# An encoder layer in split float32: one product in whole float32, and the first chunks and slices in halves

## What was changed

- U's first half (`("U", 0, 0)` and `("U", 0, 1)`, four chunks, eight slices) is computed by one float32 matmul per slice from the raw chunks and `at_whole`, a float32 copy of the transpose. These four chunks are split no more, and take no slot of `w_hi`. ScalarE copies each half of the transpose out of the bank and makes `at_hi` from the copy; `at_lo` is made from it too. U's second half is computed as before.
- The first two chunks are loaded and split in halves of 512 columns: the first halves of both, then slices 1 to 3, then the second halves.
- Slices 0 to 3 are split in two halves of 512 tokens each; before, slice 1 alone was. The keys take slice after slice, both chunks within each.
- The first values wait for chunk 3 only at their fifth slice (chunk 2 at the start); before, for both at the start. The same holds for all values.
- The tables of splits, `HIGHS` and `LOWS`, have new numbers throughout (left out).

```diff
+WHOLE = range(FIRST["U", 0, 0], FIRST["U", 0, 0] + 4)
+SPLIT = [j for j in range(N_CHUNKS) if j not in WHOLE]
...
+            def load_part(j, n):
+                done = part_in[j] if n == 0 else raw_in[j]
+                sp.dma_start(w_raw[j][:, half(n)], stream[j][:, half(n)]).then_inc(done, 16)
...
             sp.dma_start(x_first[:], x_first_in).then_inc(x_turn_in[0], 16)
-            load_chunk(0)
-            load_turned(1)
-            load_chunk(1)
-            for k in range(2, KT):
+            for j in range(2):
+                load_part(j, 0)
+            for k in range(1, 4):
+                load_turned(k)
+            for j in range(2):
+                load_part(j, 1)
+            for k in range(4, KT):
                 load_turned(k)
             load_pairs(0)
...
# ScalarE (VectorE alike, with part_lo and turned_lo_in_halves)
-            turned_hi(0)
-            chunk_in_pieces(0)
...
-            chunk_in_pieces(1)
+            turned_hi_in_halves(0)
+            part_hi(0, 0)
+            part_hi(1, 0)
+            for k in range(1, 4):
+                turned_hi_in_halves(k)
+            part_hi(0, 1)
+            part_hi(1, 1)
             made[0] = 2
-            for k in range(KT):
-                if k > 1:
-                    turned_hi(k)
-                highs("turned", k)
+            for k in range(4, KT):
+                turned_hi(k)
+                highs("turned", k - 4)
...
                 elif kind == "AT":
                     act.wait_ge(at_done, c + 1)
-                    nc.scalar.copy(at_hi[:, 4 * c:4 * c + 4, :], tiles(bank(c))).then_inc(at_hid, 1)
+                    part = (slice(None), slice(4 * c, 4 * c + 4), slice(None))
+                    nc.scalar.copy(at_whole[part], tiles(bank(c))).then_inc(at_copied, 1)
+                    act.wait_ge(at_copied, c + 1)
+                    nc.scalar.copy(at_hi[part], at_whole[part]).then_inc(at_hid, 1)
...
# TensorE
+            def whole_columns(s, out_ap, a):
+                for q in range(COUNT[s]):
+                    j = FIRST[s] + q
+                    pe.wait_ge(raw_in[SLOT[j]], 16 * slot_loads(j))
+                    for i in range(2):
+                        k = 2 * (COUNT[s] * s[2] + q) + i
+                        ins = nc.tensor.matmul(out_ap, a[:, k, :], w_raw[SLOT[j]][:, half(i)], start=k == 0,
+                                               stop=k == KT - 1)
+                    ins.then_inc(chunk_done, 1)
...
-                for k, c in [(0, 0), (1, 0), (0, 1), (1, 1)] + [(k, c) for k in range(2, KT) for c in range(2)]:
+                for k, c in [(k, c) for k in range(KT) for c in range(2)]:
...
             def values(s):
-                halves_of_k = [chunk(FIRST[s[0], s[1], 0] + q, 2 * P) for q in range(2)]
+                halves_of_k = [chunk(FIRST[s[0], s[1], 0] + q, 2 * P, waits=q == 0) for q in range(2)]
...
                     for k in range(KT):
+                        if i == 0 and k == 4:
+                            chunk(FIRST[s[0], s[1], 0] + 1, 2 * P)
...
+                elif kind == "U" and c == 0:
+                    pe.wait_ge(at_copied, 2)
+                    whole_columns(s, turn_bank(TURN["U", c]), at_whole)
                 elif kind == "U":
                     pe.wait_ge(at_lod, 2)
                     columns(s, turn_bank(TURN["U", c]), at_hi, at_lo)
```

More of the change, by code:

```diff
@@ L204, in raw_slots, with splits @@
     return slots, frees
+WHOLE = range(FIRST["U", 0, 0], FIRST["U", 0, 0] + 4)
+SPLIT = [j for j in range(N_CHUNKS) if j not in WHOLE]
+def splits(n):
+    return sum(j < n for j in SPLIT)
 def hi_slots():
@@ L210, in hi_slots @@
     for j in range(N_CHUNKS):
-        at = j if j < HI_SLOTS else min(held, key=lambda r: ENDS[held[r]])
+        if j in WHOLE:
+            slots.append(0)
+            frees.append(0)
+            continue
+        at = len(held) if len(held) < HI_SLOTS else min(held, key=lambda r: ENDS[held[r]])
         frees.append(ENDS[held[at]] if at in held else 0)
@@ L232 @@
 HIGHS = {
-    "turned": (2, 2, 2, 2, 2, 2, 2, 2), "squares": (3, 4, 4, 4, 4, 4, 4, 4), "roots": (4, 5, 5, 6, 8),
[37 rows of a table removed]
+    "turned": (2, 2, 2, 2), "squares": (2, 4, 4, 4, 4, 4, 4, 4), "roots": (4, 5, 5, 5, 6), ("Q", 0, 0): (6, 8),
[39 rows of a table added]
+LOWS = {
+    "turned": (2, 2, 2, 4), "folds": (4, 4, 4), "roots": (5, 5, 5, 6, 6), ("Q", 0, 0): (7, 8), ("AT", 0): (8, 8),
[40 rows of a table added]
     ("PG", 0, 0): (146, 147), ("PG", 0, 1): (148, 148), ("PG", 1, 0): (148, 148), ("PG", 1, 1): (148, 148),
     ("PG", 2, 0): (148, 148)}
-LOWS = {
-    "turned": (2, 2, 2, 2, 2, 2, 2, 4), "folds": (4, 4, 4), "roots": (5, 5, 5, 7, 7), ("Q", 0, 0): (7, 7),
[42 rows of a table removed]
 def slot_loads(j):
@@ L383, in encoder_layer @@
         at_hi = place("at_hi", 160 * K, [P, KT, P], F32R)
+        at_whole = place("at_whole", 176 * K, [P, KT, P])
         at_lo = place("at_lo", 164 * K, [P, KT, P], F32R)
@@ L490, in encoder_layer @@
         bias_in = [sem(f"bias_in{n}") for n in range(2)]
+        part_in = [sem(f"part_in{j}") for j in range(2)]
         raw_in = [sem(f"raw_in{r}") for r in range(RAW_SLOTS + MORE_SLOTS)]
@@ L517, in encoder_layer @@
         at_done, at_hid, at_lod = sem("at_done"), sem("at_hid"), sem("at_lod")
+        at_copied = sem("at_copied")
         chan_hid, chan_lod, ut_done, ut_hid = sem("chan_hid"), sem("chan_lod"), sem("ut_done"), sem("ut_hid")
@@ L777, in his_until @@
             def his_until(n):
-                for i in range(made[0], min(n, N_CHUNKS)):
+                for i in [j for j in SPLIT if made[0] <= j < n]:
                     act.wait_ge(raw_in[SLOT[i]], 16 * slot_loads(i))
@@ L820, in values_hi, with part_hi, turned_hi_in_halves @@
                 ins.then_inc(v_his, 1)
-            def chunk_in_pieces(j):
-                act.wait_ge(raw_in[j], 16)
-                nc.scalar.copy(w_hi_buf[j][:, 0:2 * P], w_raw[j][:, 0:2 * P]).then_inc(first_hi, 1)
-                nc.scalar.copy(w_hi_buf[j][:, 2 * P:CHUNK], w_raw[j][:, 2 * P:CHUNK]).then_inc(w_hi, 1)
+            def part_hi(j, n):
+                act.wait_ge(part_in[j] if n == 0 else raw_in[j], 16)
+                nc.scalar.copy(w_hi_buf[j][:, half(n)], w_raw[j][:, half(n)]).then_inc(first_hi if n == 0 else w_hi, 1)
+            def turned_hi_in_halves(k):
+                act.wait_ge(x_turn_in[k], 16)
+                for tt, done in ((slice(0, 4), early_hi), (slice(4, TT), h_his)):
+                    nc.scalar.activation(h_hi[:, tt, k, :], tiles(x_raw[k])[:, tt, :], ACT.Copy, scale=gain_dims[:, k:k + 1])\
+                        .then_inc(done, 1)
             act.wait_ge(pool_ready, 2)
             nc.scalar.copy(r_sum[:, 0:1], neg_halves[:, 0:1])
-            turned_hi(0)
-            chunk_in_pieces(0)
-            act.wait_ge(x_turn_in[1], 16)
-            for n, (tt, done) in enumerate(((slice(0, 4), early_hi), (slice(4, TT), h_his))):
-                nc.scalar.activation(h_hi[:, tt, 1, :], tiles(x_raw[1])[:, tt, :], ACT.Copy, scale=gain_dims[:, 1:2])\
-                    .then_inc(done, 1)
-            chunk_in_pieces(1)
+            turned_hi_in_halves(0)
[5 more added lines that the diff above has]
+            part_hi(1, 1)
             made[0] = 2
-            for k in range(KT):
-                if k > 1:
-                    turned_hi(k)
-                highs("turned", k)
+            for k in range(4, KT):
+                turned_hi(k)
+                highs("turned", k - 4)
             for m in range(TT):
@@ L961, in los_until @@
             def los_until(n):
-                for i in range(made[0], min(n, N_CHUNKS)):
-                    dve.wait_ge(w_hi, i + 1)
+                for i in [j for j in SPLIT if made[0] <= j < n]:
+                    dve.wait_ge(w_hi, splits(i) + 1)
                     lo_part(w_lo_buf[SLOT[i]][:], w_raw[SLOT[i]][:], w_hi_buf[HI_SLOT[i]][:]).then_inc(w_lo, 1)
@@ L1044, in queries, with part_lo, turned_lo_in_halves @@
                                                ALU.mult, ALU.mult).then_inc(turn_read, 1)
-            def chunk_in_pieces(j):
-                for cols, his, done in ((slice(0, 2 * P), first_hi, first_lo), (slice(2 * P, CHUNK), w_hi, w_lo)):
-                    dve.wait_ge(his, j + 1)
-                    lo_part(w_lo_buf[j][:, cols], w_raw[j][:, cols], w_hi_buf[j][:, cols]).then_inc(done, 1)
+            def part_lo(j, n):
+                his, done = ((first_hi, first_lo), (w_hi, w_lo))[n]
+                dve.wait_ge(his, j + 1)
+                lo_part(w_lo_buf[j][:, half(n)], w_raw[j][:, half(n)], w_hi_buf[j][:, half(n)]).then_inc(done, 1)
+            def turned_lo_in_halves(k):
+                for tt, his, done in ((slice(0, 4), early_hi, early_lo), (slice(4, TT), h_his, h_los)):
+                    dve.wait_ge(his, k + 1)
+                    nc.vector.scalar_tensor_tensor(h_lo[:, tt, k, :], tiles(x_raw[k])[:, tt, :], gain_dims[:, k:k + 1],
```

(44 more changed lines are left out.)

## The computation

```python
h = rmsnorm(x, g_mix)                       # x: (1, 1024, 1024)
u_f, q, k, v = split(h @ w_in)              # w_in: (1024, 4096)
y_f = real(fft2(u_f by groups of 128, ortho)) @ w_fourier_out
y_a = headwise_rmsnorm(diff_attention(q, k, v)) * (1 - lambda_init) @ w_attn_out
gates = sigmoid(h @ w_branch_gate + b)
x += (gates[0] * y_f + gates[1] * y_a) @ w_o
x += (silu(rmsnorm(x) @ w_ffn_gate) * (rmsnorm(x) @ w_ffn_up)) @ w_ffn_down
x += sigmoid(rmsnorm(x) @ w_ple_gate) * (p @ w_ple_proj)
return rmsnorm(x, g_final)
```

## Where the time went without the edit

| what | before |
| --- | --- |
| median of 3 executions | 445.83 us (444.38 to 446.3) |
| the profiled execution: time, span | 444.14 us, 441.9 us |
| spans of the 8 cores | 438.8 to 441.9 us |
| PE / PEld busy | 424.3 us (96%) / 363.4 us (82%) |
| DVE / ACT busy | 318.3 us (72%) / 258.8 us (59%) |
| granted TensorE clock | 0.994 to 0.998 |
| chain that ended last | PE 82%, DVE 6%, DMA 6%, ACT 2% |
| read from HBM | 91.04 MB |

### Profiler output for the unedited kernel

How to read it: one execution, slowest core, us unless ns; L and a number is a source line. 1 busy time by engine, 2 the same in 40 slices (tenths; PEclk the granted TensorE clock), 3 DMA queues, 4 the chain that set the end, 5 groups by cost and what they waited for, 6 DMA issues and landing times.

```text
span 441.9 us, 6455 instructions; the slowest of 8 cores (438.8 to 441.9 us)
## 1 busy us (share of the span) xinstructions
PE 424.3 (96%) x2418; PEld 363.4 (82%) x2418; DVE 318.3 (72%) x434; ACT 258.8 (59%) x362; POOL 26.8 (6%) x48
## 2 busy tenths in 40 slices
PE   6899989999999999999999999998999999999993
PEld 5689867898778899988998889996778888888783
DVE  3647799988787546156442575658999889799994
ACT  4666577778744334233322336277787966976793
POOL 0004000040001000010000100011002000000011
PEclk9999999999999999999999999999999999999998
DMA  7999578999991010310103113997999999999941
GB/s 219 314 337 307 190 229 277 299 319 277 322 299 59 1 50 1 95 49 1 47 1 95 49 36 96 297 329 254 284 333 346 336 298 336 339 325 317 337 177 49
DMA packets 26669, 91.98 MB, mean 208 GB/s; under 512 B 3472, under 2 KB 4496, under 8 KB 26640
## 3 DMA queue, kind: packets, MB, share of 16 engines
q1 hardware_dynamic: 26640, 91.58, 64.7%
HBM read 91.04 MB, written 0.52 MB: 207 GB/s over the span
## 4 chain that ended last, share of the span: by engine, by line
PE 82%; DVE 6%; DMA 6%; ACT 2%; issue 1%; POOL 1%; SPq 0%; POOLq 0%; ACTq 0%; DVEq 0%
PE banks L1269 72%; DMA w_raw<-in_stream_dram 6%; PE banks L1293 4%; PE banks L1466 4%; PE banks L1438 3%; DVE w_lo L959 2%; DVE v L1033 1%; DVE k_scaled L1021 1%; DVE x_tile L977 1%; DVE folded_lo L959 1%; POOL o_rstd L713 0%; DVE probs L1117 0%; DVE at_lo L959 0%; DVE a_nat L1097 0%; ACT junk L789 0%
## 5 line engine op out<-in xcount | busy, mean ns | idle before, releaser
L959 DVE TENSOR_TENSOR w_lo<-w_raw,w_hi 128x1024 fp32r<-128x1024 f32 (+2 forms) x150 | 174.3, 1206 | 13.0 <-ACT w_hi L782 10.2
L782 ACT CAST w_hi<-w_raw 128x1024 fp32r<-128x1024 f32 x146 | 147.7, 1051 | 31.2 <-PE banks L1269 20.1
L1269 PE MATMUL banks<-w_hi,h_hi 128*128 128x256 f32 (+1 forms) x304 | 92.0, 303 | 0.1
L1269 PE MATMUL banks<-w_hi,h_lo 128*128 128x256 f32 (+1 forms) x304 | 91.2, 300 | 0.0
L1269 PE MATMUL banks<-w_lo,h_hi 128*128 128x256 f32 (+1 forms) x304 | 91.2, 300 | 0.0
L1269 PEld LDWEIGHTS banks<-w_hi,h_hi 128*128 128x128 f32 x304 | 58.1, 191 | 2.5 <-DVE v L1033 0.5
L1269 PEld LDWEIGHTS banks<-w_hi,h_lo 128*128 128x128 f32 x304 | 58.1, 191 | 2.0
L1269 PEld LDWEIGHTS banks<-w_lo,h_hi 128*128 128x128 f32 x304 | 58.1, 191 | 1.9
L1269 PE MATMUL banks<-h_hi,w_hi 128*128 128x512 f32 x128 | 50.8, 397 | 3.5 <-DVE w_lo L959 2.9
L1269 PE MATMUL banks<-h_hi,w_lo 128*128 128x512 f32 x128 | 49.9, 390 | 0.0
L1269 PE MATMUL banks<-h_lo,w_hi 128*128 128x512 f32 x128 | 49.9, 390 | 0.0
(11 more groups left out here) (211 smaller groups left out, 689.1 us busy)
## 6 DMA issues: line engine op xcount, KB each, us to landing
w_raw<-in_stream_dram SPq DMA_DIRECT2D x148, 512.0 KB, 8.6
x_tile<-in_x_pairs_dram SPq DMA_DIRECT2D x8, 512.0 KB, 13.5
x_raw<-in_x_turned_dram SPq DMA_DIRECT2D x7, 512.0 KB, 12.8
x_first<-in_x_first_dram SPq DMA_DIRECT2D x1, 516.0 KB, 4.8
gain_mix<-in_g_mix_dram SPq DMA_DIRECT2D x1, 512.0 KB, 17.7
gate_f<-in_b_branch_gate_dram SPq DMA_DIRECT2D x1, 512.0 KB, 5.5
distance<-const_distance_dram SPq DMA_DIRECT2D x1, 512.0 KB, 4.8
gate_a<-in_b_branch_gate_dram SPq DMA_DIRECT2D x1, 512.0 KB, 9.3
```

The lines of the kernel that those rows point to most:

```text
L782: nc.scalar.copy(w_hi_buf[HI_SLOT[i]][:], w_raw[SLOT[i]][:]).then_inc(w_hi, 1)
L959: return nc.vector.tensor_tensor(dst, src, hi.bitcast(F32), ALU.subtract)
L1269: ins = nc.tensor.matmul(out_ap, a, b, start=first and q == 0, stop=last and q == 2)
```

## On the chip

Run time went down by 0.5%.

| | before | changed |
| --- | --- | --- |
| median of 8 executions | 445.7 us | 443.19 us |
| lowest | 444.12 us | 442.01 us |
| ratio to before, 95% interval | | 0.995 (0.9926 to 0.9974) |
| spans of the 8 cores in the trace | 438.8 to 441.9 us, mean 440.2 | 436.5 to 440.9 us, mean 438.4 |

Timed again on another chip, the same changed kernel came to 0.9971 (0.9951 to 0.9991). The gain is real and small: 0.3 to 0.5%. The medians take in executions in a slower state (two of the eight of each kernel here, one or two dies at a lower granted clock), while every ratio compares the other executions alone; so the medians differ by 2.5 us and the ratio of 0.995 stands for 2.2 us.

A forecast was written before the change was run, and what follows sets the result against it. TensorE, busy almost without a break, was taken as the bound. 1.8 (start) + 2.3 (U's waits) - 1.7 (whole products) = 2.4 us, less 0.2 for shifted splits: 445.8 - 2.2 = 443.6 us, range 441.3 to 446.4.

The forecast's parts named there:

- The start: First key slices up to the roots' product: about 2.4 us of TensorE waiting go, 1.8 us of it kept.
- no bytes more ahead of the tiles: DMA queue at the start: the change moves no bytes ahead of the tiles of x; lead cut to about 1.6 us.
- U's two waits: TensorE's waits ahead of U for the transpose's low part, 1.23 us, and behind it for queries, 1.08: both go, 2.3 us.
- The price of a whole product: U's first half, eight slices: whole float32 at 0.95 us each instead of three passes at 0.71, 1.7 us lost.
- The lower bound: One whole float32 product in U takes at least 0.54 us, from float32 transposes at 0.136 us per 128 columns.
- U's net: Around U: 2.3 us of waiting removed less 1.7 us for whole float32 products, 0.6 us gained.
- The tables: Shifted splits of chunks, from new numbers in the split tables: 0.2 us lost.
- The way to the other side: Whole product well over 1 us, splits delaying TensorE in attention and last stages: 447.5 us; chance of slower 0.14.

## Review

### Why the time was right and its sum was not

The main cause of the gain is the first half of U (the product of the transposed sums with columns of `w_in`) in whole float32. It takes the low part of that transpose, `at_lo`, and the split of four chunks out of the path where VectorE held TensorE up. With that part alone the kernel took 0.996 of the time before, on two chips (intervals 0.9938 to 0.9982 and 0.9943 to 0.9977), 1.8 us; the whole change took 0.995 on one chip and 0.9971 on another. The rest of the change gives nothing that can be measured.

The forecast was 443.6 us, 2.2 us faster, and 443.19 was measured beside 445.7 before, 2.5 us by the medians and 2.2 by the ratio. It got there with one term far too large and one too small, so that the total came out near is luck.

- **The start (forecast: 2.4 us of waiting removed, 1.8 kept; measured: nothing).** This step failed. With the start alone changed the kernel took 0.9998 of the time before, and with the start alone undone in the changed kernel the ratio was 0.9972 against 0.9971. The first half of the step held in part: TensorE reached the values 1.5 us sooner, not 2.4, and on the slowest core of the changed kernel a wait of 0.94 us for a slice's low part still stood among the keys. The forecast also named the right place where the lead is cut, the product that needs the diagonal of roots, but gave it 1.6 us of room where there was none to keep. Two things went wrong. The room was read from one core, the slowest, where the diagonal was done at 43.1 us and TensorE came at 44.7; the mean over the cores is 42.9 and 43.84 us, 0.9 us of room, and single cores have between 0.15 and 1.8. And "no bytes more ahead of the tiles" was taken for "no later": the tiles came 0.66 us later with the new start, and with it a core had moved some 0.2 MB less by 20 us; between 10 and 15 us the queues moved about 277 GB/s instead of about 311, at a busy share no lower. Over the nine traces of kernels with the old or the new start, the product of the roots begins at 44.06 us with the old start and 44.10 with the new, and the wait ahead of it grows from 0.05 to 1.53 us. With one chunk more loaded ahead of them, the tiles came 1.8 us later than in the changed kernel, that product 1.9 us later, and the kernel took 1.004: it hangs on the tiles.
- **U's two waits (forecast: 2.3 us; measured: 2.6).** This held, and more. From start to start, U comes 1.37 us sooner behind the transposes of `a_nat` (5.20 less 3.83 us), and the queries' transposes come 0.64 us sooner behind U (4.07 less 3.43) though four slices in it cost 0.59 more: 2.6 us of waiting in all. The idle figures of the rows, 1.23 and 1.08, are too small for this, as they count from the modelled end of the row before. Ahead of U that row starts at 64.31 us and ends at 64.70; at the pace of 0.227 us the next would have started at 64.54, and it starts at 65.93, which is 1.39 us.
- **The price of a whole product (forecast: 1.7 us for eight slices, between 0.54 and 0.95 us each; measured: 1.2).** Four slices take 3.43 us from start to start, 0.857 us each, against 0.71 for three passes. The value lies between the bounds, but the one taken was too high by 0.5 us. The lower bound, 0.54 us from float32 transposes at 0.136 us each, was misread: the eight transposes of that row are two groups of four with a gap between. Without the gap one takes 0.108 us, and the bound would have been 0.43.
- **So U's net (forecast 0.6 us, measured 1.2 by the rows and 1.8 by the times).** 2.6 less 1.2 would be 1.4 us; the mean of the cores shows 1.2 of it (the changed kernel is 0.3 us ahead at the transposes of `a_nat` and 1.53 behind U). On another chip the way from those transposes to behind U takes 17.79 us with only the start changed and 16.61 with only U changed, 1.2 us again. The 0.6 us between that and the 1.8 of the times was not located, and it lies within their intervals (0.8 to 2.8 and 1.0 to 2.5 us).
- **The tables (forecast: 0.2 us lost; measured: nothing).** With the old tables the changed kernel took 0.9976, with its own 0.9971; the intervals cover each other.
- **The way to the other side** (a whole product well over 1 us, and waits from newly placed splits) did not come: 0.857 us, and the lead of 1.5 us at `u_nat` is still 1.3 us at the feed-forward part.

The start was put 1.8 us too high, and U 0.6 us too low by the rows or 1.2 by the times: the misses cancel in part. What this leaves open: why the queues move less with the new start. Half chunks with rows of 2 KB instead of 4 KB and the new order came together, and were not taken apart. It is not shown either that whole float32 is the only way to U's gain: the chain ahead of U in the kernel before has three splits of chunks, 3.40 us of VectorE, ahead of the low part of the transpose, and no kernel was run that only moves these splits behind it.

### What to carry to other kernels

A lead won early lasts only up to the next wait on something that the change does not hasten; find that wait in the chain and read its room on all cores, not on the slowest alone. Where a vector engine's splits hold TensorE up, a whole float32 product can pay though TensorE works longer: here 1.2 us more of matmuls bought off some 2.6 us of waiting. When several parts are changed at once, time each alone: of three parts here one carried everything, and the total hid it.

### What the runs showed of the hardware

- A float32 product of 128 x 128 by 128 x 512 is two matmul rows in the records and takes 0.857 us, 3.8 times the 0.227 us of one float32r pass at the same granted clock (0.99 to 1.0 of 2.4 GHz). The rows themselves (instructions of that line, core 4 of the changed kernel; min, median and max in ns, then first and last start):

```profile
L1334 PE MATMUL banks<-w_raw,at_whole x16: 590/592/595, 62.3 to 69.2; 128*128 128x512 f32 x16
```

  The Trainium skill, page "FP8 and Floating Point Precision", section "TensorE Precision Notes", says that true FP32 takes four passes through the array; by that rule the price would be 4 x 0.227 = 0.91 us, an estimate, and the trace agrees to 6%.
- Eight float32 transposes of 128 columns without a gap take 1.03 us by their row, the last one 0.27, so they follow one another in (1.03 - 0.27) / 7 = 0.108 us. A float32 product takes 0.857 / 4 = 0.214 us per 128 columns, twice as long: transposes are no measure for it. The row of 1.23 us in the kernel before holds a gap, which its weight loads show (timeline, PEld, core 4):

```profile
60.70 0.42 PEld L1293 LDWEIGHTS banks<-packed,a_nat 128*128 128x128 f32 x4 [0.47 <-issue]
61.29 0.42 PEld L1293 LDWEIGHTS banks<-packed,a_nat 128*128 128x128 f32 x4 [0.18 <-issue]
```

- A DMA share of 1.0 does not mean one rate: from 10 to 15 us 257 and 315 GB/s were moved at a share of 1.01, on the same core of one chip, by two kernels that load the same bytes in another order and two of the chunks in halves. The cause is not shown.
